# Gate stores of a hybrid encoder layer: issued by GpSimd's queue in place of the sync engine's

## What was changed

The store of a gate moves from the program of the sync engine to that of GpSimd. Its place in the plan, its wait on the gate, its size and the semaphore that it raises stay the same.

```diff
--- before.py
+++ after.py
@@ gpsimd_program
+                elif kind == "gstore":
+                    g, = key
+                    _, k, c, t = fills[gates[g]]
+                    q.wait_ge(s_gate, g + 1)
+                    br, dc = divmod(4 * k + c, 8)
+                    pool.dma_start(out=GT[t, dc, :, br, :], in_=gob[g % NGOB][:]).then_inc(s_gob[g % NGOB], 16)
                 elif kind == "mwload":
@@ sync_program
-                elif kind == "gstore":
-                    g, = key
-                    _, k, c, t = fills[gates[g]]
-                    q.wait_ge(s_gate, g + 1)
-                    br, dc = divmod(4 * k + c, 8)
-                    sp.dma_start(out=GT[t, dc, :, br, :], in_=gob[g % NGOB][:]).then_inc(s_gob[g % NGOB], 16)
```

## What the kernel has to compute

```python
h = rms_norm(x, g_mix)
qa, ka, va, qb, kb, vb, qm, gate_logits = split(h @ w_in)      # 4096 tokens a core, D = 1024
oa = banded_attention(rms_norm(qa), rms_norm(ka), va, sink)    # window 128, 8 heads
ob = dilated_attention(rms_norm(qb), rms_norm(kb), vb)         # 3 groups, dilation 1, 4, 16
om = memory_attention(rms_norm(qm), mem keys, mem values)      # 256 memory tokens
y_br = einsum('nsbc,bcd->nsbd', stack([oa, ob, om]), w_branch)
gates = sigmoid(gate_logits + b_gate)                          # 3 branches x 1024 channels
x = x + sum_over_branches(gates * y_br) @ w_out
x = x + square(relu(rms_norm(x, g_mlp) @ w_up)) @ w_down
```

## Where the time went without the edit

| what | value |
|---|---|
| time, median of 3 runs | 2680.33 us (2673.4 to 3036.51) |
| the profiled execution's own time | 2667.89 us |
| its span, slowest core (all cores) | 2666.8 us (2651.5 to 2666.8) |
| mean granted TensorE clock of the cores | 0.983 to 0.987 |
| PE busy | 2508.0 us, 94% of the span |
| VectorE busy | 1345.7 us, 50% |
| ScalarE busy | 1179.0 us, 44% |
| GpSimd busy | 272.3 us, 10% |
| DMA queue of the sync engine and ScalarE (q1) | 318.96 MB, 37.7% of the 16 DMA engines' span |
| DMA queue of GpSimd (q0) | 47.71 MB, 12.2% |

### One profiled run, no edit

How to read it: one execution, slowest core, us unless ns; L and a number is a source line. 1 busy time by engine, 2 the same in 40 slices (tenths; PEclk the granted TensorE clock), 3 DMA queues, 4 the chain that set the end, 5 groups by cost and what they waited for, 6 DMA issues and landing times.

```text
span 2666.8 us, 43965 instructions; the slowest of 8 cores (2651.5 to 2666.8 us)
## 1 busy us (share of the span) xinstructions
PE 2508.0 (94%) x13780; PEld 1210.1 (45%) x13780; DVE 1345.7 (50%) x2250; ACT 1179.0 (44%) x2090; POOL 272.3 (10%) x239
## 2 busy tenths in 40 slices
PE   5877799999999989998998799999999999999999
PEld 2333344444455435554555344444444444444444
DVE  3565457887777635654566677662213123132231
ACT  4555467777787875555554133241202112021120
POOL 1111100000000001000101555520000000000000
PEclk9999999999999999999999899999999999999999
DMA  6234955654575576667679799983111201112010
GB/s 155 99 108 130 168 117 107 127 127 111 126 136 120 135 205 194 184 181 205 181 237 274 253 278 324 321 258 129 56 40 40 79 24 56 40 40 79 24 40 32
DMA packets 242174, 369.48 MB, mean 139 GB/s; under 512 B 37856, under 2 KB 186592, under 8 KB 235648
## 3 DMA queue, kind: packets, MB, share of 16 engines
q1 hardware_dynamic: 218784, 318.96, 37.7%
q0 software_dynamic: 23168, 47.71, 12.2%
HBM read 282.13 MB, written 148.96 MB: 162 GB/s over the span
## 4 chain that ended last, share of the span: by engine, by line
PE 84%; DMA 6%; ACT 3%; DVE 3%; issue 3%; SPq 2%; ACTq 0%; DVEq 0%; POOL 0%; POOLq 0%
PE p_b L1052 17%; PE p_b L1041 17%; PE p_b L959 16%; PE p_b L994 10%; PE p_b L1006 6%; PE p_b L991 5%; PE p_b L1018 4%; PE p_b L839 3%; PE p_b L793 3%; PE p_b L972 2%; DMA t_Rb<-sRD 1%; DMA sQB<-t_sst 1%; DMA t_qtz<-sQA 1%; ACT t_lnb L1089 1%; DMA sGT<-t_gob 1%
## 5 line engine op out<-in xcount | busy, mean ns | idle before, releaser
L959 PE MATMUL p_b<-t_hT,t_wt 128*128 128x512 bf16 x2112 | 511.1, 387 | 42.6 <-DVE t_sst L1242 34.4
L1176 ACT ACTIVATE t_rl<-p_b 128x512 f32<-128x512 f32 x256 | 152.7, 597 | 673.8 <-PE p_b L1041 672.1
L1041 PE MATMUL p_b<-t_h2Tt,t_wup 128*128 128x512 bf16 x2048 | 443.5, 379 | 0.0
L1052 PE MATMUL p_b<-t_wdn,t_upT 128*128 128x512 bf16 x2048 | 443.3, 379 | 0.0
L994 PE MATMUL p_b<-t_hT,t_wt 128*128 128x512 bf16 x1536 | 361.9, 381 | 8.5 <-ACT t_tgb L1143 8.3
L959 PEld LDWEIGHTS p_b<-t_hT,t_wt 128*128 128x128 bf16 x2112 | 207.4, 99 | 297.6 <-issue 69.6
L1401 DVE TENSOR_TENSOR t_upT<-t_rl 128x512 bf16<-128x512 f32 x256 | 177.2, 692 | 268.6 <-ACT t_rl L1176 268.4
L1052 PEld LDWEIGHTS p_b<-t_wdn,t_upT 128*128 128x128 bf16 x2048 | 200.4, 98 | 241.6
L1041 PEld LDWEIGHTS p_b<-t_h2Tt,t_wup 128*128 128x128 bf16 x2048 | 200.3, 98 | 241.2
L1407 DVE TENSOR_TENSOR t_x<-p_b,t_x 128x512 f32<-128x512 f32 x64 | 44.3, 692 | 392.6 <-PE p_b L1052 392.6
L1143 ACT ACTIVATE t_tgb<-p_b,t_par 128x512 f32<-128x512 f32 x192 | 131.9, 687 | 197.2 <-PE p_b L994 182.0
(11 more groups left out here) (108 smaller groups left out, 2621.3 us busy)
## 6 DMA issues: line engine op xcount, KB each, us to landing
sGT<-t_gob SPq DMA_DIRECT2D x192, 128.0 KB, 4.1
t_gr<-sGT SPq DMA_DIRECT2D x64, 384.0 KB, 10.1
t_wt<-w_in POOLq DMA_DIRECT2D x17, 1024.0 KB, 13.9
t_xt<-x SPq DMA_DIRECT2D x32, 512.0 KB, 6.2
t_xr<-x SPq DMA_DIRECT2D x32, 512.0 KB, 9.3
y<-t_xr SPq DMA_DIRECT2D x32, 512.0 KB, 10.2
t_x<-y SPq DMA_DIRECT2D x32, 512.0 KB, 4.0
y<-t_x SPq DMA_DIRECT2D x32, 512.0 KB, 2.9
```

The source lines that it names most:

```text
L959: h = pe.matmul(bank[b][:, :], lhsT=w[:, kc, u.wcol:u.wcol + 128], rhs=src[:, kc, :], **st)
L1041: h = pe.matmul(bank[b][:, :].rearrange("p (s q) -> p s q", s=4), lhsT=wup[:, kc, c * 128:(c + 1) * 128], rhs=h2Tt[t % 2][:, :, kc, :], st ...
L1052: h = pe.matmul(bank[b][:, :], lhsT=upT[:, c, s * 128:(s + 1) * 128], rhs=wdn[:, c, half * 512:(half + 1) * 512], start=c == 0, stop=c == 31)
L1176: act.activation(out=rl[n % 2][:], in_=bank[n % 3][:, :], func=AF.Relu).then_inc(s_relu, 1)
```

## Measured

New time over old: 0.997, so close to no change.

The changed kernel took 2671.39 us (median) against 2681.74 us of the kernel before in the same comparison: 0.997 of the time, 95% interval 0.9959 to 0.9981. A second comparison, on one chip, gave 0.9979 (0.9963 to 0.9995). So the change wins 0.2 to 0.3%. Ratios leave out executions in which one die ran at a lower clock, which medians still hold.

The account below looks back on a forecast made before the run. TensorE was taken to bound the stage, attention B, with only its 24 us of idle time to win. The sum was 2680 - 12 + 4 + 2 = 2674 us, range 2654 to 2698 us (8 times in 10).

Parts of the forecast that it names:

- The win term: In attention B, waits for gate buffers go and half of TensorE's 24 us of idle time comes back: 12 us.
- The loads of keys no longer stand behind gates: In the sync engine's queue in attention B, key loads are freed from gate waits; within the 12 us, no own size.
- The mask term: On GpSimd in attention B, masks start up to 1 us later in 24 steps; 4 us of it reaches TensorE.
- The weight-load term: On GpSimd's queue, a store right behind a weight load may land too late a few times: 2 us lost.
- The way to the other side: Every store on GpSimd's queue lands as slowly as its weight loads: 65 us more, 2745 us; slower by over 2%: 0.05.

## Afterwards

### Why the prediction was right, and where its sum was not

The time was forecast as 2674 us, little changed, and came out as 2671.39 us, 0.997 of the kernel before (0.9959 to 0.9981).

**The main cause.** In the kernel before, the gate stores stood in the sync engine's queue behind the store of attention B's output, which waits for a product that waits for the denominators to come back from DRAM. After each of the four denominators of the first half, VectorE found all five gate buffers full and waited, 2.3 to 7.6 us on nearly every core, which held up the tanh and TensorE. With the stores on GpSimd's queue these waits are gone: from gate 80 to gate 184 (of 192, by the starts on VectorE, mean of the cores, two traces each) takes 243.1 to 243.3 us in place of 249.5 to 250.4, 6 to 7 us. Moving only the 33 stores that fall near the denominators gives 6 us of it and 0.9978 (0.9967 to 0.9989) of the time. The prediction named this mechanism, stores that stand behind others that wait for engines, from six waits of VectorE in the trace, though not the denominators as the place.

**The win term, 12 us, was nearly double the size.** It was taken as half of TensorE's 24 us of idle time in the stage. The stage gave back 6 to 7 us. Two of VectorE's six waits lie at the very end of the stage, and much of the rest of that idle time has other causes. A row of the kernel before already bounded what could come back by way of the tanh: TensorE waited only 8.3 us of the 24 for the tanh (first line), and 4.7 us in the changed kernel (second line).

```profile
PE p_b L994 <- ACT t_tgb L1143: 8.3, 4, 3.4
```

```profile
PE p_b L994 <- ACT t_tgb L1143: 4.7, 4, 1.7
```

From gate 76 to gate 120, where the denominators are, TensorE's idle time fell by about 4 us in the mean of the eight cores (13.9 and 14.3 us to 9.8 and 9.9). The other 3 us of the win are of its clock, which the prediction did not count: after such idle time the granted clock fell to half (1.2 GHz) for a while, which cost 4.1 and 4.5 us there before and 1.3 and 1.1 us after. The slowest cores show both in the stretch from 1180 to 1290 us (TensorE busy 93.65 us at a granted clock of 0.97 before, 101.05 us at 1.00 after); these 110 us hold more work in the changed kernel, so their idle times, 16.35 and 8.95 us, overstate the gain:

```profile
1180.00:1290.00 110.00, 93.65 (x641) 48.92 (x642) 52.23 (x107) 58.28 (x91) 12.94 (x8) 0.97 0.70 197
```

```profile
1180.00:1290.00 110.00, 101.05 (x720) 53.96 (x718) 56.68 (x118) 66.14 (x102) 39.23 (x55) 1.00 0.70 216
```

**"The loads of keys no longer stand behind gates" was worth nothing.** With GpSimd issuing the stores and the sync engine still waiting for each gate, 243.6 us in all on one core, the time from the first gate to gate 184 was 422.1 us, as in a trace of the changed kernel without those waits (426.3 and 427.2 us before). TensorE waited for keys 8.2 us before and 6.0 us after on the slowest cores; over all cores it was 0.5 to 8.2 us and 0 to 7.0 us. The timed ratio of that kernel, 0.9988 (0.9977 to 0.9999), does not exclude a small share.

**The mask term, 4 us, was nothing that shows.** The prediction let GpSimd's masks start later, behind the issues, and counted 4 us of that on TensorE. Two kernels that keep the stores behind the weight loads on the sync engine, one with 177 stores on GpSimd and one with 33, reach gate 184 in 420.6 and 420.7 us. An issue took 0.54 us, where the sum used the 0.94 us of the 1 MB weight loads, and TensorE's wait for GpSimd's masks was 0.7 us before and 0.5 us after. The term charged TensorE for work of an engine whose results it hardly waited for.

**The weight-load term, 2 us, was the right cause and about the right size.** It was the cost of stores that stand right behind GpSimd's weight loads. Right behind the first load five stores took 12.0 us to land (median), the next six 2.3 us; VectorE waited 3.9 to 8.6 us at gates 34 and 66 on every core. That cost 2.3 to 3.6 us by gate 72. The Trainium skill, on the page "DMA: Bandwidth & Descriptors", section "Two DMAs through the same engine are not ordered", says that within one queue of one DMA engine descriptors start in order. The trace agrees: the load ahead took 12.8 us itself, and the five stores landed 0.7 to 2.3 us after it. On the sync engine's queue three stores issued beside the same load in the kernel before landed in 6.7 to 8.3 us, late too, but within the 11 us that five buffers give at 2.2 us a gate. With the 15 stores right behind the three loads put back on the sync engine's queue the loss is gone (0.9962, 0.9949 to 0.9976), and with those 15 alone on GpSimd's the kernel is slower, 1.004 (1.0024 to 1.0055).

**The way to the other side did not come.** It had every store land as slowly as a weight load. The median of all 192 stayed at 4.1 us; 14 took over 9 us, 13 of them right behind one of the three loads.

In the stage the sum is thus about -7 + 3 = -4 us by two traces (-3.2 and -4.7 us), where the prediction had -12 + 4 + 2 = -6. The timed runs of two comparisons say -5 to -11 us and -1 to -10 us by their intervals (0.9959 to 0.9981, and 0.9963 to 0.9995). Some of this difference stays open: the mean core span of the second comparison fell by 7.3 us (standard error 1.3 us) and the stage of its trace by 4.7 us. Before the first gate and after gate 184 the cores of one execution differ by 6 to 16 us among themselves, so single traces cannot place the rest.

That the forecast came so near is in part luck: some 5 us too much win and 4 us of a mask cost that did not come have opposite signs, and the range of 2654 to 2698 us would have held no change at all as well. What the prediction had right is the mechanism of the win and that of the loss.

### What to carry to other kernels

A queue that issues in order makes every transfer wait for whatever the items ahead of it wait for (7.5 us at one output store here); look for short stores of a full ring that stand behind an item with a long chain (store, load back, compute, store). Moving those few was enough here: 33 stores gave as much of the stage as 177. Before moving them, look at what the other queue holds: here small stores right behind a large load landed with the load, and a ring of buffers must be deep enough to outlast it (5 buffers at 2.2 us a gate, 87.3 us for the first 40, did not outlast 12 us). Size such a win by the bounding engine's own wait on the chain (8.3 us here) and not by a share of its idle time (24 us). The best kernel of this study kept 15 of 192 stores where they were and took 0.9962 (0.9949 to 0.9976) of the time before; it was not compared with the changed kernel in one comparison.

### What the runs showed of the hardware that was not expected

A store of 128 KB cost GpSimd 0.54 us to issue, against 0.90 us for a 1 MB load with a change of type, and 0.33 us on the sync engine; the time from issue to landing had the same median, 4.1 us, on both queues. The 192 issues did not slow VectorE: its gate operation took 442 ns on the mean before and 447 ns after.

Idle times of a few us cost TensorE more than their own length here. In attention B, from the first gate to gate 184, it stood idle 14.8 and 15.3 us in two traces of the kernel before, and lost another 4.1 and 4.5 us while its granted clock stood at half afterwards; in the kernel with only the stores behind the weight loads moved it was 21.2 and 7.5 us (means of the eight cores).

The Trainium skill, on the page "DMA: Bandwidth & Descriptors", section "Rules for kernel authors", says that spreading transfers over the engines' queues does not help bandwidth and "only saves sequencer issue time". Here the issue time went up, by 0.21 us a store, and the time fell; what the second queue saved was the wait behind another transfer's wait, 6 to 7 us in the stage.
